# A hybrid trunk on one core: mixers and dense part as plain float32 products, steps in another order, expert weights loaded from the dense part on

## The diff under test

All products of the mixers and of the dense part take the weights from the ring and the activations as they are, one plain float32 product where there were three float32r passes. The splitting by ScalarE and VectorE, its buffers and signals go. The ring grows from 6 to 8 units and is no longer freed by the split but by the product that reads it. The state input product `bu` was one float32r pass over three stacked blocks (96 rows); it becomes a float32 product over 32 rows, and the DMAs that stacked `b` and `u` (twelve each in a layer) go. The state output `ys` sums four products where it summed two, which spares GpSimd two additions. The steps of the mixer come in another order, one list for each layer; k, v and u leave PSUM by ScalarE. The first part of the experts' ring is now free of earlier buffers (13,136 words a partition), and its loads are interleaved with the loads of the dense part from unit G2 on.

```diff
-    MIXER = (["q0", "q1", "k0", "k1", "v0", "v1", "u0", "h0", "b0", "c0"] + [f"gC{n}" for n in range(GU)]
-             + ["gA0", "gA1"] + [f"brA{n}" for n in range(QW // UC)] + [f"gA{n}" for n in range(2, GU)]
-             + [f"gB{n}" for n in range(GU)] + [f"wo{n}" for n in range(GU)])
+    GATED = ([f"gC{n}" for n in range(GU)] + ["gA0"] + [f"brA{n}" for n in range(QW // UC)]
+             + [f"gA{n}" for n in range(1, GU)] + [f"gB{n}" for n in range(GU)] + [f"wo{n}" for n in range(GU)])
+    MIXER = [["q0", "k0", "q1", "k1", "v0", "v1", "u0", "h0", "b0", "c0"] + GATED,
+             ["u0", "q0", "k0", "q1", "k1", "v0", "v1", "h0", "b0", "c0"] + GATED]
...
-    RING = 6
-    PARTS = 3
-    STACK = 3
-    BR_AT = RING * UW
-    BB_AT = BR_AT + UW
-    PARTS_AT = BB_AT + UW
-    HS_AT = PARTS_AT + 2 * PARTS * UW
-    XS_AT = HS_AT + 4 * FT * L
-    MISC_AT = XS_AT + 2 * KT * L
-    LATE_AT = MISC_AT + 4 * 2 * L
+    RING = 8
     MOE_SIZE = 21 * HW
-    assert MOE_SIZE - LATE_AT >= P + 16 * DEPTH * SJ + L + 5 * SJ
+    CW2 = -(-CT * (L + 2) // 8) * 8
+    LATE_WORDS = P + 16 * DEPTH * SJ + L + 5 * SJ
+    MISC_WORDS = 4 * P + CT * CW + 3 * SJ * 2 * GH + 2 * L + CT * L + CW2
+    LATE_AT = MOE_SIZE - LATE_WORDS
+    MISC_AT = LATE_AT - MISC_WORDS
+    MERGED_IN = MISC_AT - KT * L
+    BR_AT = MERGED_IN - UW
+    RING_AT = BR_AT - RING * UW
+    assert RING_AT > 0
...
-    STEPS = [("q", 0), ("q", 1), ("k", 0), ("k", 1), ("v", 0), ("v", 1), ("z", 0), ("bbT", 0),
-             ("u", 0), ("softplus", 0), ("h", 0), ("b", 0), ("c", 0), ("tail", 0)]
-    BU_AFTER = [0, 1, 3, 4, 7, 8, 10, 11]
-    YS_FOUR_AFTER = [7, 14]
-    for t in range(2 * KT):
-        STEPS.append(("gC", t) if t < KT else ("gA", t - KT))
-        if t == 1:
-            STEPS.append(("attend", 0))
-        if t == 2:
-            STEPS += [("z", 1), ("softplus", 1)]
-        if t == 4:
-            STEPS.append(("tail", 1))
-        if t == KT - 1:
-            STEPS.append(("attend", 1))
-        if t in YS_FOUR_AFTER:
-            STEPS.append(("ys", YS_FOUR_AFTER.index(t)))
-        if t in BU_AFTER:
-            STEPS.append(("bu", BU_AFTER.index(t)))
-        if t == 14:
-            STEPS.append(("gelu", 0))
-    STEPS.append(("glu", 0))
-    STEPS += [("gB", t) for t in range(KT)]
-    STEPS += [("wo", t) for t in range(KT)]
...
+    def gate_steps(t):
+        return [("gC", t) if t < KT else ("gA", t - KT)]
+
+    FIRST_STEPS = [[("q", 0), ("k", 0), ("q", 1), ("z", 0), ("k", 1), ("v", 0), ("softplus", 0), ("v", 1), ("tail", 0),
+                    ("bbT", 0), ("u", 0), ("h", 0), ("attend", 0), ("b", 0), ("z", 1), ("c", 0), ("bu", 0),
+                    ("softplus", 1)],
+                   [("bbT", 0), ("u", 0), ("q", 0), ("bu", 0), ("k", 0), ("q", 1), ("z", 0), ("bu", 1), ("k", 1),
+                    ("v", 0), ("softplus", 0), ("bu", 2), ("v", 1), ("tail", 0), ("bu", 3), ("h", 0), ("attend", 0),
+                    ("b", 0), ("z", 1), ("ys", 0), ("bu", 4), ("c", 0), ("softplus", 1), ("bu", 5)]]
+    BU_AFTER = [{0: 1, 2: 2, 4: 3, 6: 4, 8: 5, 9: 6, 11: 7}, {1: 6, 3: 7}]
+    YS_AFTER = [{5: 0, 13: 1}, {7: 1}]
+    GLU_AFTER = [15, 9]
+    TAIL_AFTER, ATTEND_AFTER = 2, 6
+    STEPS = []
+    for l in range(DEPTH):
+        steps_of = list(FIRST_STEPS[l])
+        for t in range(2 * KT):
+            steps_of += gate_steps(t)
+            if t == TAIL_AFTER:
+                steps_of.append(("tail", 1))
+            if t == ATTEND_AFTER:
+                steps_of.append(("attend", 1))
+            if t in YS_AFTER[l]:
+                steps_of.append(("ys", YS_AFTER[l][t]))
+                if YS_AFTER[l][t] == 1:
+                    steps_of.append(("gelu", 0))
+            if t in BU_AFTER[l]:
+                steps_of.append(("bu", BU_AFTER[l][t]))
+            if t == GLU_AFTER[l]:
+                steps_of.append(("glu", 0))
+        steps_of += [("gB", t) for t in range(KT)]
+        steps_of += [("wo", t) for t in range(KT)]
+        STEPS.append(steps_of)
...
-            b_stack = before_experts.enter_context(nc.sbuf_tensor("b_stack", [P, SJ, 2, P], F32R))
-            parts = before_experts.enter_context(nc.sbuf_tensor("parts", [P, PARTS, 2, UW], F32R))
-            hs = before_experts.enter_context(nc.sbuf_tensor("hs", [P, 4 * FT * L], F32R))
-            xs = before_experts.enter_context(nc.sbuf_tensor("xs", [P, 2 * KT * L], F32R))
-            u_high = before_experts.enter_context(nc.sbuf_tensor("u_high", [P, CT * L], F32))
+            merged = before_experts.enter_context(nc.sbuf_tensor("merged", [P, KT, L], F32))
+            b_turned = before_experts.enter_context(nc.sbuf_tensor("b_turned", [P, CT, 2, P], F32))
...
+            early = [at for at in FIRST_ATOMS if not free_after(*at)]
+            late = [at for at in FIRST_ATOMS if free_after(*at)]
+            EARLY_FROM = STREAM.index((0, "G2"))
+
+            for n, (l, name) in enumerate(STREAM):
+                if n == 1:
+                    sp.wait_ge(params_loaded, 16 * PARAMS)
+                if name in ("gC0", "gB0"):
+                    if name == "gB0":
+                        sp.wait_ge(work_done, Group((l, "gC", KT - 1)).done)
+                    elif l:
+                        sp.wait_ge(work_done, Group((l - 1, "gB", KT - 1)).done)
+                    w = w_br_c[l] if name == "gC0" else w_br_b[l]
+                    sp.dma_start(unit_view(br_slot[:, :], "br"), rows(w)).then_inc(br_full, 16)
+                if n >= RING:
+                    sp.wait_ge(*used_up(*STREAM[n - RING]))
+                if name[0] in "GUD":
+                    c = int(name[1:])
+                    src = {"G": dense_gate, "U": dense_up, "D": dense_down}[name[0]][0]
+                    src = rows(src[UC * c:UC * c + UC, :]) if name[0] == "D" else cols(src, UC * c)
+                else:
+                    src = mixer_source(l, name)
+                sp.dma_start(unit_view(ring[:, n % RING, :], name), src).then_inc(slot_full[n % RING], 16)
+                if n >= EARLY_FROM and (n - EARLY_FROM) % 2 == 0 and (n - EARLY_FROM) // 2 < len(early):
+                    at_s, at_a = early[(n - EARLY_FROM) // 2]
+                    load_piece(*UNITS[at_s], at_a, at_a + 1, 0, True)
...
-                s = SPLIT.index((l, name))
-                pe.wait_ge(lo_ready, s + 1)
-                return [unit_view(parts[:, s % PARTS, q, :], name) for q in range(2)]
-
-            def raw_weights(l, name):
-
                 n = STREAM.index((l, name))
                 pe.wait_ge(slot_full[n % RING], 16 * (n // RING + 1))
                 return unit_view(ring[:, n % RING, :], name)
 
-            def three(a, b, ia, ib):
-
-                return [(a[x][ia], b[y][ib]) for x, y in ((0, 0), (0, 1), (1, 0))]
-
-            def x_tile(k, tokens=slice(0, L)):
-                return (slice(0, P), k, tokens)
-
-            def await_x(event, k):
-
-                pe.wait_ge(xs_ready, event * KT + k + 1)
+            def tile_of(w, k, t):
+
+                return w[:, k, t * P:t * P + P]
...
                         w = weights(l, f"{kind}{t}")
                         for k in range(KT):
-                            if kind == "q" and t == 0:
-                                await_x(3 * l, k)
+                            if (kind, t) == ("qu"[l], 0):
+                                pe.wait_ge(xn_ready, 2 * l * KT + k + 1)
                             for q in range(2):
-                                pairs = three(w, x_parts, x_tile(k, slice(q * P, q * P + P)), x_tile(k))
-                                last = accumulate(bank[:, q * L:q * L + L], pairs, start=k == 0 and q == 0,
-                                                  stop=k == KT - 1, shared=True)
+                                last = nc.tensor.matmul(bank[:, q * L:q * L + L], tile_of(w, k, q), xnT[:, k, :],
+                                                        start=k == 0 and q == 0, stop=k == KT - 1,
+                                                        skip_group_check=True)
                         last.then_inc(work_done, 1)
                     elif kind == "v":
                         w = weights(l, f"v{t}")
                         for tt in range(TT):
-                            pairs = []
-                            for k in range(KT):
-                                pairs += three(x_parts, w, x_tile(k, slice(tt * P, tt * P + P)), x_tile(k))
+                            pairs = [(tile_of(xnT, k, tt), w[:, k, :]) for k in range(KT)]
...
-                            pe.wait_ge(b_stacked, STACKED * (l + 1))
-                            pe.wait_ge(u_stacked, STACKED * (l + 1))
+                            pe.wait_ge(b_ready, l + 1)
+                            pe.wait_ge(u_ready, l + 1)
+                        r = slice(32 * (t % 4), 32 * (t % 4) + 32)
                         for q in range(2):
-                            last = nc.tensor.matmul(bank[:, q * L:q * L + L], b_stack[0:32 * STACK, t, q, :],
```

(181 more changed lines are left out.)

339 lines of the change are left out of this document (91 added, 248 removed).

## What the kernel has to compute

```python
def hybrid_mixer(xn, w_in, ..., w_br_a, w_br_b, w_br_c, w_out):
    proj = xn @ w_in
    q, k, v, u_ssm, h_conv, b_gate, c_gate, gate_logits = jnp.split(proj, IN_SPLITS, axis=-1)
    y_a = stick_breaking_attention(q, k, v) @ w_br_a
    y_b = s5_ssm(u_ssm, ...) @ w_br_b
    y_c = short_conv(h_conv, b_gate, c_gate, conv_w) @ w_br_c
    g = jax.nn.sigmoid(gate_logits).reshape(bsz, l, N_BRANCH, D_MODEL)
    merged = g[:, :, 0] * y_a + g[:, :, 1] * y_b + g[:, :, 2] * y_c
    return merged @ w_out

def swiglu(x, w_gate, w_up, w_down):
    return (jax.nn.silu(x @ w_gate) * (x @ w_up)) @ w_down

def reference(...):
    h = x
    for i in range(DEPTH):                       # DEPTH = 2
        h = h + hybrid_mixer(rms_norm(h, norm_mix[i]), ...)
        xn = rms_norm(h, norm_ffn[i])
        h = h + (swiglu(xn, ...) if i % 2 == 0 else moe_swiglu(xn, ...))   # FF_DIM = 3584
    return rms_norm(h, final_norm)
```

## The kernel as it stood

| what | value |
|---|---|
| time, median of 3 runs | 1520.22 us |
| span of the profiled execution | 1519.9 us |
| TensorE busy, granted clock | 1458.8 us (96%), 0.991 of full speed |
| VectorE, ScalarE, GpSimd busy | 603.5, 346.8, 218.8 us |
| 0 to 40 us | TensorE busy 28.57, DMA share 0.95 |
| 40 to 80, 80 to 120 us | TensorE busy 36.77, 37.72 |
| 320 to 360 us (dense) | TensorE 40.00, VectorE 22.43, ScalarE 16.97 us, DMA share 0.56, 185 GB/s |
| 720 to 760 us (first expert) | TensorE 40.00 us, DMA share 0.88, 347 GB/s |
| 760 to 1500 us (experts) | TensorE 709.98 of 740 us, DMA share 1.00, 421 GB/s |
| idle time of TensorE, by what ended it | expert down products: VectorE 15.4, DMA 11.1 us; expert gate and up products: DMA 1.4 us; float32r products: VectorE's `parts` 5.9, `xs` 3.6, `hs` 1.0 us |

### Profiler output for the unedited kernel

How to read it: one execution, slowest core, us unless ns; L and a number is a source line. 1 busy time by engine, 2 the same in 40 slices (tenths; PEclk the granted TensorE clock), 3 DMA queues, 4 the chain that set the end, 5 groups by cost and what they waited for, 6 DMA issues and landing times.

```text
span 1519.9 us, 29186 instructions
## 1 busy us (share of the span) xinstructions
PE 1458.8 (96%) x13063; PEld 905.8 (60%) x13063; DVE 603.5 (40%) x931; ACT 346.8 (23%) x426; POOL 218.8 (14%) x279
## 2 busy tenths in 40 slices
PE   6999999999999999999999999999899998999987
PEld 6998999999999989994323333233233332332332
DVE  5898777755556578653021210211002012102112
ACT  5543355344445453331100000000000000000001
POOL 3447379300000047200000000000000000000000
PEclk9999999999999999999999999999999999999999
DMA  9562475555554462589899999999999999999994
GB/s 268 171 219 94 128 247 176 186 192 169 185 189 146 140 215 84 190 318 421 343 397 410 424 426 426 425 426 425 424 426 425 426 426 424 426 426 426 426 424 203
DMA packets 127997, 468.07 MB, mean 308 GB/s; under 512 B 8448, under 2 KB 93440, under 8 KB 105344
## 3 DMA queue, kind: packets, MB, share of 16 engines
q1 hardware_dynamic: 124960, 464.54, 78.2%
q0 software_dynamic: 416, 1.05, 0.3%
q10 hardware_dynamic: 2496, 0.61, 0.2%
HBM read 461.98 MB, written 1.05 MB: 305 GB/s over the span
## 4 chain that ended last, share of the span: by engine, by line
PE 57%; DMA 7%; DVE 2%; ACT 1%; POOL 1%; issue 1%; DVEq 0%; SPq 0%; ACTq 0%; POOLq 0%
PE work L1195 14%; PE acc L1217 12%; PE acc L1195 12%; PE work L812 11%; DMA moe_ring<-in_moe_w_down 7%; PE ssm_y L1195 3%; PE acc L1155 2%; PE acc L1168 1%; DVE arena L1983 1%; DVE arena L1981 1%; PE acc L812 0%; POOL arena L2075 0%; PE work L839 0%; POOL arena L2163 0%; PE acc L903 0%
## 5 line engine op out<-in xcount | busy, mean ns | idle before, releaser
L812 PE MATMUL work<-xs,parts 128*128 128x256 f32 x3600 | 452.5, 286 | 10.4 <-DVE parts L1557 5.9
L812 PEld LDWEIGHTS work<-xs,parts 128*128 128x128 f32 x3600 | 441.2, 193 | 15.3 <-issue 10.9
L1217 PE MATMUL acc<-moe_ring,arena 128*32 128x512 f32 x2240 | 250.8, 607 | 26.6 <-DVE arena L1983 15.4
L1557 DVE TENSOR_TENSOR parts<-ring,parts 128x2048 fp32r<-128x2048 f32 x94 | 221.3, 2358 | 112.0 <-ACT parts L1290 111.7
L1195 PE MATMUL work<-moe_ring,arena 128*32 128x448 f32 x2560 | 264.1, 539 | 0.0
L1195 PE MATMUL acc<-moe_ring,arena 128*32 128x448 f32 x2048 | 216.6, 540 | 4.3 <-issue 2.9
L1290 ACT ACTIVATE parts<-ring 128x2048 fp32r<-128x2048 f32 x94 | 179.2, 1908 | 90.6 <-PE work L812 63.2
L1217 PEld LDWEIGHTS acc<-moe_ring,arena 128*32 128x32 f32 x2240 | 73.1, 112 | 202.9 <-issue 168.0
L1195 PEld LDWEIGHTS work<-moe_ring,arena 128*32 128x32 f32 x2560 | 83.8, 110 | 156.7 <-issue 156.0
L1195 PEld LDWEIGHTS acc<-moe_ring,arena 128*32 128x32 f32 x2048 | 64.1, 110 | 132.7 <-issue 127.9
L1990 DVE STREAM_TRANSPOSE arena<-acc 128x768 f32<-128x768 f32 x8 | 7.9, 982 | 247.9 <-PE acc L1173 247.9
(11 more groups left out here) (320 smaller groups left out, 1114.3 us busy)
## 6 DMA issues: line engine op xcount, KB each, us to landing
moe_ring<-in_moe_w_up SPq DMA_DIRECT2D x60, 1792.0 KB, 27.7
moe_ring<-in_moe_w_gate SPq DMA_DIRECT2D x51, 1792.0 KB, 25.4
moe_ring<-in_moe_w_down SPq DMA_DIRECT2D x43, 2048.0 KB, 31.6
ring<-in_w_in SPq DMA_DIRECT2D x44, 1024.0 KB, 6.6
moe_ring<-in_moe_w_gate SPq DMA_DIRECT2D x26, 896.0 KB, 10.9
moe_ring<-in_moe_w_down SPq DMA_DIRECT2D x18, 1024.0 KB, 30.2
ring<-in_dense_w_gate SPq DMA_DIRECT2D x14, 1024.0 KB, 5.0
ring<-in_dense_w_up SPq DMA_DIRECT2D x14, 1024.0 KB, 5.0
```

Source lines behind the costliest of these rows:

```text
L812: last = nc.tensor.matmul(out_ap, a, b, start=start and n == 0, stop=stop and n == len(pairs) - 1, skip_group_check=shared)
L1217: last = nc.tensor.matmul(acc[GRP * q:GRP * q + GRP, b, :], eh[:, half, D_FIRST[u] + f + kk, g * GRP:g * GRP + GRP], w[f + kk][:, col * OU ...
L1557: tt(parts[:, s % PARTS, 1, :], ring[:, n % RING, :], parts[:, s % PARTS, 0, :].bitcast(F32), ALU.subtract).then_inc(lo_ready, 1)
```

## Expected

The prediction took TensorE to bound the kernel ahead of the experts. From 1520 us, 102 for plain products and 9 for state products were added and 17 for waits, slack and early loads taken off: 1614 us, range 1600 to 1630.

## On the chip

New time over old: 1.0728, so slower.

The changed kernel takes 1631.28 us (median of 4 executions, 1627.84 to 1633.07) where the kernel before takes 1520.47 us: a ratio of 1.0728, 95% interval 1.0712 to 1.0743. It is slower by 111 us. The profiled execution is the fastest of the four, 1627.84 us, span 1626.1 us.

What follows compares the result with a forecast made beforehand.

Steps and rivals of the forecast that it cites:

- TensorE sets the pace ahead of the experts; the splitting is nearly all hidden: Dense part: every 40 us window full of matmuls, VectorE busy about 22 us, DMA about half; splitting nearly all hidden there.
- The products of the state-space branch's state input and output cost 9 us more: State input loses its stacked form of one pass, state output doubles its products: some 9 us more.
- A product costs 0.068 us more, 102 us in all: 1504 products ahead of the experts: plain 0.429 us against 0.361 us for three passes, adding 102 us on TensorE.
- Waits and slack of 15 us go: TensorE's first 680 us, idle some 21 us: split-part waits (about 10 us) go, short-burst slack shrinks; 15 us saved.
- The early expert loads save 2 us: Expert stage, TensorE and DMA both near full, waits for weights 12.5 us in all: early loads save only 2 us.
- The strongest other way: Plain products at the three passes' pace (0.36 us), only removed waits count: about 1510 us; any faster outcome given 2%.

## Review

### Why it went as it did

**The main cause.** The mixers and the dense part are bound by TensorE, and a plain float32 product of 128x128 by 256 costs it 0.4317 us where the three float32r passes cost 0.3600 us (both from the unbroken rhythm of a dense chunk of 48 products, 20.72 against 17.28 us). Over 1504 products that is 108 us, beside a loss of 111 us. Two runs show it from both sides: the kernel before with nothing changed but the products took 1618.3 us against 1520.6, and the changed kernel with three passes put back took 1524.4 us against 1631.3. Doing away with the splitting and what went with it lowered the busy time of VectorE by 258 us and of ScalarE by 194 us; in the dense part TensorE had waited 1.0 us for VectorE.

**What was forecast.** The prediction was 1614 us, slower for this very reason, in a range of 1600 to 1630 us. The way was right, the median of 1631.3 us lies 1.3 us above the range. The profiled executions differ by 106.2 us where the prediction had 94. The steps, one by one:

- *TensorE sets the pace ahead of the experts; the splitting is nearly all hidden.* Right in the dense part: 40.00 of 40 us busy before and after, and with no splitting but three passes still 336 passes in 40 us. In the mixers there were waits, and they are judged below.
- *The products of the state-space branch's state input and output cost 9 us more.* This is the step that failed most: they cost 19.9 us more. A state input step went from 0.25 us (two stacked passes over 96 rows) to 1.25 us (two plain products over 32 rows), both read from how much the step lengthens the repeat around it, 16 times: 16.0 us. A state output step went from 1.20 to 2.17 us, four times: 3.9 us. The two stacked passes had cost no more than two passes of the long stretches; two plain products at the long stretch's price would have cost 0.86 us, and 0.39 us a step came on top. With the state input as single passes the kernel took 1622.7 us, 8.5 us less.
- *A product costs 0.068 us more, 102 us in all.* The mechanism held, the size was 5.8 us short: 0.0717 us and 107.8 us. The forecast had 0.429 us for a plain product, out of a mixed stretch of 4.60 us read to 0.01 us, and 0.361 us for three passes. Both could be read better in the profile before: the dense chunk gives 17.28 / 48 = 0.360 us, and 16 plain records of the same form stand in a row at the start of layer 1:

```profile
472.78 3.62 PE L839 MATMUL work<-arena,neg_ones 128*128 128x256 f32 x16
476.24 2.17 PE L819 MATMUL ssm_y<-ident,neg_ones 128*128 128x128 f32 x18
```

  They take 476.24 - 472.78 = 3.46 us, 0.4325 us a product, which would have given 109 us.
- *Waits and slack of 15 us go.* Right in kind and 5.2 us too small. The front, all that lies ahead of the first expert product, grew by 107.5 us where its products grew by 107.8 + 19.9, so 20.2 us were saved. TensorE's idle time there fell from 22.2 us (busy 667.8 of 690.0 us) to 10.8 us (786.7 of 797.5), which is 11.4 us; two stretches of mixer 0 no longer run at a slower clock, some 3 us (below); the eight products that sum the squares ahead of mixer 0 took 3.69 us in place of 5.79. Where the last 3.7 us come from is open. The splitting did not have to go for this: with it kept and only the products made plain the front saved 10.5 us, since slower products give the same splitting more time; with no splitting, the new order and ring, and three passes it saved 17.8 us (19.9 - 2.1).
- *The early expert loads save 2 us.* No run shows that they save anything. The expert stage was 1.3 us shorter in the profiled execution, but TensorE's waits for expert weights came to 13.2 us after and 12.5 us before, so the 1.3 us cannot be put down to the loads. With the early loads put back behind the mixer the kernel took 1630.4 us, no difference within the intervals: the queues have room ahead of the first expert product and bring the same 6.4 MB there.

```profile
L1112 PE MATMUL acc<-moe_ring,arena 128*32 128x512 f32 x2240 | 248.7, 603 | 26.6 <-DVE arena L1744 15.4 <-DMA moe_ring<-in_moe_w_down 11.2
...
L1090 PE MATMUL acc<-moe_ring,arena 128*32 128x448 f32 x2048 | 216.6, 540 | 4.9 <-issue 2.9 <-DMA moe_ring<-in_moe_w_up 2.0
```

In the profiled executions the difference is 107.8 + 19.9 - 20.2 - 1.3 = 106.2 us; the 20.2 us are what is left of the front's growth, and some 16.5 us of them were found in rows of their own. Against the forecast the products came 5.8 us and the state products 10.9 us dearer, the saving 5.2 us larger and the expert stage's 0.7 us smaller, 12.2 us together. That the time still fell near the range is in part luck, as two of the misses offset each other. The medians differ by 110.8 us; the four executions of the changed kernel spread over 5 us and the profiled one is the fastest of them, and where in the kernel the slower ones lose their 3 to 5 us no profile shows.

**The strongest other way**, that a plain product would go at the pace of the three passes (about 1510 us in all), is excluded by the chunk of 20.72 us.

The Trainium skill says under TensorE Precision Notes of "FP8 and Floating Point Precision" that true float32 takes 4 passes through the array. If those passes cost what a float32r pass costs, a plain product would last 4/3 of the three; in this trace it lasts 1.20 of them (0.4317 against 0.3600 us), so a float32r pass, at 0.1200 us, is dearer than a quarter of a plain product, at 0.1079 us. What the trace shows beside it is that weight loads fill 40.00 of 40 us with float32r passes and 35.22 us with plain products; that the loads hold the passes back from a quicker pace is argued from this, not shown.

### What to carry to other kernels

Before trading several reduced passes for one full-precision product, price both on the engine that is full: 0.360 us against 0.432 us here, in stretches that repeat without a gap, times the count. Work saved on engines that are idle half of the time was worth only the waits that it had caused, and half of the saving came without it, because the bound engine got slower. A small group of odd products between others deserves its own price, read from how much it lengthens the repeat around it: here 1.25 us, where its own start to the next start shows 1.05 us and the price of the long stretch gives 0.86 us. Loading ahead was worth nothing where the queues had room before the first use.

### What the runs showed of the hardware

- Products over 32 rows, standing in twos between products over 128 rows, cost more than full ones. Two plain ones lengthened the repeat by 1.25 us, where two of the long stretch take 0.86 us; two single float32r passes by 0.62 us against 0.24 us. That is some 0.38 us more for a step in both forms, while a step of two passes over 96 rows cost 0.25 us and nothing on top (0.24 us where its neighbours were made plain products and it stayed). Which property of the 32-row products brings it was not tested. The Trainium skill, "TensorE: Matmul & The Clock Gate", section LDWEIGHTS, says that a 32x128 weight load takes as long as a 128x128 one; the trace agrees nearly, 184 ns a load against 190 ns.
- Short waits of TensorE stood beside a lower clock. In the kernel before, the windows with its waits for split weights (2.64 us ahead of 26.86 us, 3.23 us ahead of 74.31 us) had a mean granted clock of 0.91, a mixture of 2.4 and 1.2 GHz, and those between and after them 1.00. The 96 passes behind the second wait took 13.23 us where 96 take 11.68 us in the dense part, 1.55 us more. In the changed kernel with three passes put back a wait of 2.64 us, for the state output, again stood in a window of 0.91. But the changed kernel's wait of 2.06 us ahead of 129.81 us stood beside 1.00, as did one of 2.45 us in the run with single state input passes. After the change neither wait for split weights is there, and the clock is 1.00 in the same windows. Before, windows of 20 us, and last the passes behind the second wait:

```profile
20.00:40.00 20.00, 17.36 (x133) 17.18 (x132) 15.21 (x39) 13.14 (x16) 8.36 (x21) 0.91 1.10 329
40.00:60.00 20.00, 20.00 (x170) 19.72 (x170) 15.13 (x31) 6.74 (x4) 13.77 (x24) 1.00 0.83 276
60.00:80.00 20.00, 16.77 (x128) 16.59 (x127) 19.08 (x41) 11.78 (x10) 2.76 (x2) 0.91 0.12 31
80.00:100.00 20.00, 20.00 (x153) 18.26 (x152) 19.61 (x21) 8.55 (x8) 5.26 (x3) 1.00 0.98 306
...
74.31 13.23 PE L812 MATMUL work<-xs,parts 128*128 128x256 f32 x96 [3.23 <-DVE parts L1557]
```

and after:

```profile
20.00:40.00 20.00, 20.00 (x102) 17.40 (x101) 17.95 (x75) 4.33 (x5) 10.03 (x17) 1.00 1.09 329
40.00:60.00 20.00, 20.00 (x94) 17.27 (x94) 10.98 (x13) 5.05 (x6) 4.08 (x5) 1.00 0.82 273
60.00:80.00 20.00, 20.00 (x105) 16.91 (x104) 0.69 (x1) 3.13 (x4) 1.27 (x2) 1.00 0.43 145
```
